# Eight residual and four normed tiles in borrowed buffers, expert weights requested in slots 36 to 40, fourteen cast experts: a decoder layer on eight cores

## What was changed

Residual tiles use a ring of eight: the four own buffers and the four `xn` buffers of incoming tiles, and each is loaded in slot 20 + i. Normed tiles use a ring of four: two own buffers and the two `hb` buffers. Tiles that land in borrowed buffers wait for their last use by the first norm; the waits for the buffer's own earlier contents reach back eight and four tiles. The weights of experts 0 and 1 and the down tile of expert 2 are requested in slots 36, 38 and 40, and gate/up of experts 2 and 3 right after mixing; before, 0 and 1 came after mixing and the others after the first gathers. VectorE's dispatch waits for no store at its start; the waits stand before the write of `oidx`, before the gate/up loads of experts 2 and 3 and before the clearing of `wov`. Fourteen experts are cast (4, 6, ..., 30) in slots 5 to 31, in place of thirteen (4, 6, ..., 22, 25, 27, 29) in slots 5 to 33. Several semaphores are reused with an offset.

```diff
--- before.py
+++ after.py
@@ -28,7 +28,7 @@
...
 NU = 32
-PC = [4, 6, 8, 10, 12, 14, 16, 18, 20, 22, 25, 27, 29]
+PC = [4, 6, 8, 10, 12, 14, 16, 18, 20, 22, 24, 26, 28, 30]
 LATE = []
...
@@ -182,6 +182,8 @@
...
         xr = [Z(D) for _ in range(4)]
+        xb = xr + xn
+        h2b = [Z(D, BF16) for _ in range(2)] + hb
         yT = [[Z(512, BF16) for _ in range(4)] for _ in range(2)]
...
@@ -191,7 +193,7 @@
...
         aT = [Z(512, BF16) for _ in range(3)]
-        xT = Z(D); h2b = [Z(D, BF16) for _ in range(2)]
+        xT = Z(D)
         junk = Z(D, BF16)
...
@@ -315,14 +317,14 @@
...
         xrL = [land(f"xrL{i}") for i in range(4)]
-        xsS = [land(f"xsS{i}") for i in range(4)]
-        h2S = [land(f"h2S{i}") for i in range(2)]
+        xsS = [land(f"xsS{i}") for i in range(8)]
+        h2S = [land(f"h2S{i}") for i in range(4)]
 
...
         wgucL = [land(f"wgucL{i}") for i in range(NWG)]
-        wgupL = [xsS[i].later(4) for i in range(NWG)]
+        wgupL = [xsS[i].later(2) for i in range(NWG)]
         wdcL = [land(f"wdcL{i}") for i in range(NWD)]
...
@@ -338,13 +340,13 @@
...
         zaL = [land(f"zaL{i}") for i in range(4)]
-        wpgL, wppL, gfinL = land("wpgL"), land("wppL"), land("gfinL")
-        p16L = [land(f"p16L{i}") for i in range(3)]
+        wpgL, wppL, gfinL = idL.later(1), woutL.later(1), colpL.later(1)
+        p16L = [wlxL.later(3), wlx2L.later(1), winL.later(2)]
         xtL = [xnL[g].later(8) for g in range(4)]
         ytL = [xrL[i].later(4) for i in range(4)]
-        outS = land("outS")
-
-        cast_slot = {5: [4], 9: [6], 13: [8], 16: [10], 18: [12], 20: [14], 22: [16], 24: [18], 26: [20], 28: [22], 30: [25], 31: [27], 33: [29]}
+        outS = laterL.later(6)
+
+        cast_slot = {5: [4], 9: [6], 13: [8], 16: [10], 18: [12], 20: [14], 21: [16], 23: [18], 24: [20], 25: [22], 27: [24], 28: [26], 30: [28], 31: [30]}
         SB, TB, VB, KB = (4, 5), 6, 7, 1
...
@@ -358,22 +360,27 @@
...
                 def load_r(i):
-                    if i >= 4:
-                        sp.wait_ge(*t_sq.at(i - 4))
-                        sp.wait_ge(*t_hb.at(2 * (i - 4) + 1))
-                        sp.wait_ge(*t_tf.at(2 * (i - 4) + 1))
-                        sp.wait_ge(*xsS[i % 4].at(i // 4 - 1))
+                    if i >= 8:
+                        sp.wait_ge(*t_sq.at(i - 8))
+                        sp.wait_ge(*t_hb.at(2 * (i - 8) + 1))
+                        sp.wait_ge(*t_tf.at(2 * (i - 8) + 1))
+                        sp.wait_ge(*xsS[i % 8].at(i // 8 - 1))
+                    elif i >= 4:
+                        sp.wait_ge(*n_hb.at(28 + i - 4))
+                        sp.wait_ge(*n_sq.at(28 + i - 4))
                     else:
                         sp.wait_ge(*c_act.at(3))
-                    sp.dma_start(out=xr[i % 4], in_=x_d[T_OWN + i * P:T_OWN + (i + 1) * P, :]).then_inc(*xrL[i % 4].do(i // 4))
+                    if i >= 4:
+                        sp.wait_ge(*xrL[i % 4].at(i // 4 - 1))
+                    sp.dma_start(out=xb[i % 8], in_=x_d[T_OWN + i * P:T_OWN + (i + 1) * P, :]).then_inc(*xrL[i % 4].do(i // 4))
 
...
                     sp.wait_ge(*o_xl.at(2 * i + 1))
-                    sp.dma_start(out=xs_d[i * P:(i + 1) * P, :], in_=xr[i % 4]).then_inc(*xsS[i % 4].do(i // 4))
+                    sp.dma_start(out=xs_d[i * P:(i + 1) * P, :], in_=xb[i % 8]).then_inc(*xsS[i % 8].do(i // 8))
 
...
                     sp.wait_ge(*t_hb.at(2 * i + 1))
-                    sp.dma_start(out=h2_d[i * P:(i + 1) * P, :], in_=h2b[i % 2]).then_inc(*h2S[i % 2].do(i // 2))
+                    sp.dma_start(out=h2_d[i * P:(i + 1) * P, :], in_=h2b[i % 4]).then_inc(*h2S[i % 4].do(i // 4))
 
...
@@ -395,8 +402,8 @@
...
                         store_x(s - 25)
-                    if 0 <= s - 22 < 16:
-                        load_r(s - 22)
+                    if 0 <= s - 20 < 16:
+                        load_r(s - 20)
                     if 0 <= s - 27 < 16:
...
@@ -635,7 +642,7 @@
...
                         cg = hf * 4 + c
-                        ins = pe.transpose(bank(b)[:, c * P:(c + 1) * P], xr[i % 4][:, cg * P:(cg + 1) * P], id32)
+                        ins = pe.transpose(bank(b)[:, c * P:(c + 1) * P], xb[i % 8][:, cg * P:(cg + 1) * P], id32)
                     ins.then_inc(*t_tf.do(2 * i + hf))
...
@@ -974,7 +981,7 @@
...
                         act.wait_ge(*t_hb.at(2 * (i - 4) + 1))
-                    act.activation(junk, xr[i % 4], AF.Square, accum_out=sst[i % 4][:, 0:1]).then_inc(*t_sq.do(i))
+                    act.activation(junk, xb[i % 8], AF.Square, accum_out=sst[i % 4][:, 0:1]).then_inc(*t_sq.do(i))
 
...
@@ -1300,7 +1307,7 @@
...
                     sl = slice(dh * 512, (dh + 1) * 512)
-                    dve.scalar_tensor_tensor(xr[i % 4][:, sl], bank(b), sso[i % 4][:, 2:3], xr[i % 4][:, sl], ALU.mult, ALU.add
+                    dve.scalar_tensor_tensor(xb[i % 8][:, sl], bank(b), sso[i % 4][:, 2:3], xb[i % 8][:, sl], ALU.mult, ALU.add
                                              ).then_inc(*o_xa.do(2 * i + dh))
...
@@ -1309,7 +1316,7 @@
...
                     sl = slice(dh * 512, (dh + 1) * 512)
-                    dve.scalar_tensor_tensor(xr[i % 4][:, sl], bank(b), rsl[(i // 4) % 2][:, i % 4:i % 4 + 1], xr[i % 4][:, sl], ALU.mult, ALU.add
+                    dve.scalar_tensor_tensor(xb[i % 8][:, sl], bank(b), rsl[(i // 4) % 2][:, i % 4:i % 4 + 1], xb[i % 8][:, sl], ALU.mult, ALU.add
                                              ).then_inc(*o_xl.do(2 * i + dh))
...
@@ -1325,11 +1332,13 @@
...
                     dve.wait_ge(*t_rs.at(i))
-                    if i >= 2:
-                        dve.wait_ge(*h2S[i % 2].at(i // 2 - 1))
+                    if i >= 4:
+                        dve.wait_ge(*h2S[i % 4].at(i // 4 - 1))
+                    elif i >= 2:
+                        dve.wait_ge(*n_tr.at(30 + i % 2))
                     for hf in range(2):
                         sl = slice(hf * 512, (hf + 1) * 512)
-                        dve.scalar_tensor_tensor(h2b[i % 2][:, sl], xr[i % 4][:, sl], sst[i % 4][:, 2:3], gbc2[:, sl], ALU.mult, ALU.mult
+                        dve.scalar_tensor_tensor(h2b[i % 4][:, sl], xb[i % 8][:, sl], sst[i % 4][:, 2:3], gbc2[:, sl], ALU.mult, ALU.mult
                                                  ).then_inc(*t_hb.do(2 * i + hf))
...
@@ -1484,7 +1493,7 @@
...
                 dve.wait_ge(*o_xl.at(31)); dve.wait_ge(*t_sq.at(15)); dve.wait_ge(*t_hb.at(31)); dve.wait_ge(*t_tf.at(31))
-                dve.wait_ge(*t_mr.at(15)); dve.wait_ge(*xsS[3].at(3)); dve.wait_ge(*h2S[0].at(7)); dve.wait_ge(*h2S[1].at(7)); dve.wait_ge(*t_lg.at(15))
+                dve.wait_ge(*t_mr.at(15)); dve.wait_ge(*t_lg.at(15))
                 dve.wait_ge(*r_rs.at(3)); dve.wait_ge(*o_as.at(15)); dve.wait_ge(*o_oL.at(31)); dve.wait_ge(*r_ss.at(3))
...
@@ -1608,6 +1617,10 @@
...
                 assert dn[0] - 1 == D_LAST, dn[0]
+                for k in range(4):
+                    dve.wait_ge(*xsS[k].at(1))
+                for k in range(4):
+                    dve.wait_ge(*h2S[k].at(3))
                 dve.tensor_copy(oidx[:, 0:NOVF], ebf).then_inc(*d_ov.do(0))
@@ -1834,6 +1847,14 @@
...
                         clear_gathers()
+                    if s == 36:
+                        load_gu(0)
+                        load_d(0)
+                    if s == 38:
+                        load_gu(1)
+                        load_d(1)
+                    if s == 40:
+                        load_d(2)
                     if 0 <= s + 1 < 3:
...
@@ -1863,16 +1884,17 @@
...
 
-                pool.wait_ge(*t_hb.at(31))
-                for E in range(2):
-                    load_gu(E)
-                    load_d(E)
+                for k in range(4, 8):
+                    pool.wait_ge(*t_tf.at(31)); pool.wait_ge(*t_sq.at(15)); pool.wait_ge(*t_hb.at(31)); pool.wait_ge(*xsS[k].at(1))
+                pool.wait_ge(*h2S[2].at(3)); pool.wait_ge(*h2S[3].at(3)); pool.wait_ge(*h2S[0].at(3)); pool.wait_ge(*h2S[1].at(3))
+                load_gu(2)
+                load_gu(3)
                 pool.wait_ge(*e_zero.at(3))
...
                     gather(i)
-                load_gu(2); load_d(2)
-                load_gu(3)
+                for k in range(4):
+                    pool.wait_ge(*xsS[k].at(1))
                 pool.memset(wov.bitcast(F32), 0.0).then_inc(*e_zero.do(4))
...
```

## The computation

```python
for i in range(DEPTH):                      # DEPTH = 1, D = 1024, 16384 tokens
    h = rmsnorm(x, g_mix[i]);  proj = h @ w_in[i]
    attn = sliding_window_attention(q, k, v, sinks[i])      # window 128
    lru = rg_lru(conv(lx)) * gelu(lg)                       # width 512, scan over positions
    mix = concat([rmsnorm(attn), rmsnorm(lru)])
    x = x + mix @ w_out[i]                                  # residual tiles, stored to xscr
    h2 = rmsnorm(x, g_ffn[i])                               # normed tiles, stored to h2scr
    # 4 groups x 8 experts; top-1 group, then top-2 experts in it; SwiGLU, width 512
    x = x + hierarchical_moe(h2, ..., w_gate, w_up, w_down) # 32 experts
    x = x + sigmoid(rmsnorm(x) @ w_ple_gate[i]) * (p[i] @ w_ple_proj[i])
return rmsnorm(x, g_final)
```

## The kernel as it stood

| | before |
|---|---|
| time, median of 3 | 1403.35 us (1401.46 to 1404.93) |
| profiled execution: span of the slowest core | 1416.4 us (cores 1390.4 to 1416.4) |
| PE busy | 1057.3 us, 75% |
| DVE / ACT / POOL busy | 692.4 / 675.4 / 596.9 us |
| mean granted TensorE clock, core 2 | 0.880 |
| DMA: software queue / hardware queue | 144.04 MB / 113.96 MB |
| casts to `wbf` (`wbf<-wall`) | 39 of 1024 KB, 28.6 us to landing |
| float32 expert loads (`sb_R<-wall`) | 57 of 1024 KB, 20.2 us to landing |

### Its profile

One profiled execution on the slowest core, in us unless ns is written; L12 is line 12 of the kernel. 1 busy time (PEld: TensorE's weight loads), 2 busy tenths in 40 slices (PEclk: granted clock), 3 DMA queues, 4 the chain that ended last, 5 costly groups with the idle time before them and its releaser, 6 DMA issues.

```text
span 1416.4 us, 25839 instructions; the slowest of 8 cores (1390.4 to 1416.4 us)
## 1 busy us (share of the span) xinstructions
PE 1057.3 (75%) x7783; PEld 702.4 (50%) x7882; DVE 692.4 (49%) x1228; ACT 675.4 (48%) x1105; POOL 596.9 (42%) x730
## 2 busy tenths in 40 slices
PE   2544567767888666827679999899997999484883
PEld 1212224434555444526457777677775767362331
DVE  1687778769989675564112222222221222114784
ACT  3767668867878564101223333333332333123673
POOL 6577674435442121204414444444443434011553
PEclk9666789889999987855989999999998999797997
DMA  8998899997778988384999999999999799948996
GB/s 171 185 137 140 145 146 132 129 155 127 119 134 140 133 150 163 134 137 90 210 222 222 225 229 228 243 207 225 223 173 219 200 243 210 227 132 286 259 291 194
DMA packets 75542, 259.67 MB, mean 183 GB/s; under 512 B 24072, under 2 KB 30984, under 8 KB 56080
## 3 DMA queue, kind: packets, MB, share of 16 engines
q0 software_dynamic: 48592, 144.04, 63.0%
q1 hardware_dynamic: 26816, 113.96, 25.4%
HBM read 432.78 MB, written 111.15 MB: 384 GB/s over the span
## 4 chain that ended last, share of the span: by engine, by line
PE 39%; DMA 24%; DVE 15%; issue 10%; ACT 5%; POOL 5%; DVEq 1%; ACTq 0%; POOLq 0%; SPq 0%
PE ps L767 17%; PE ps L784 9%; DMA sb_R<-wall,sb_R 7%; DMA yscr<-sb_R 6%; DMA h2scr<-sb_R 4%; DVE sb_R L1174 3%; PE ps L745 2%; DMA sb_R<-xin 2%; PE ps L830 2%; PE ps L485 2%; DMA sb_R<-w_in 2%; DVE sb_R L1270 2%; POOL sb_R L1702 1%; DMA sb_R<-ident 1%; DMA sb_R<-sb_R 1%
## 5 line engine op out<-in xcount | busy, mean ns | idle before, releaser
L767 PE MATMUL ps<-sb_R 128*128 128x256 bf16 x3008 | 356.1, 278 | 44.2 <-DMA sb_R<-wall,sb_R 41.2
L767 PEld LDWEIGHTS ps<-sb_R 128*128 128x128 bf16 x3008 | 298.1, 99 | 101.5 <-issue 46.0
L1862 POOL DMA_INDIRECT yscr<-sb_R x94 | 94.9, 1009 | 324.1 <-DVE sb_R L1627 312.2
L1619 DVE TENSOR_TENSOR sb_R<-sb_R,ps 128x512 bf16<-128x512 f32 x94 | 64.5, 688 | 310.7 <-PE ps L767 307.0
L784 PE MATMUL ps<-sb_R 128*128 128x512 bf16 x705 | 169.5, 381 | 21.6 <-DVE sb_R L1619 19.1
L1067 ACT ACTIVATE sb_R<-ps 128x512 f32<-128x512 f32 x94 | 56.1, 598 | 214.0 <-PE ps L767 213.2
L1627 DVE COPY sb_R<-ps 128x512 f32<-128x512 f32 x94 | 65.1, 692 | 183.1 <-PE ps L784 126.2
L1847 POOL DMA_INDIRECT sb_R<-h2scr,sb_R x94 | 97.4, 1036 | 73.9 <-DVE sb_R L1600 45.5
L1061 ACT COPY sb_R<-ps 128x1024 bf16<-128x1024 bf16 x94 | 90.6, 1015 | 74.7 <-PE ps L745 74.7
L1074 ACT COPY sb_R<-ps 128x512 f32<-128x512 f32 x94 | 55.8, 594 | 145.6 <-PE ps L784 102.8
L784 PEld LDWEIGHTS ps<-sb_R 128*128 128x128 bf16 x752 | 71.0, 97 | 90.0 <-issue 22.9
(11 more groups left out here) (249 smaller groups left out, 2013.2 us busy)
## 6 DMA issues: line engine op xcount, KB each, us to landing
sb_R<-wall POOLq DMA_DIRECT2D x57, 1024.0 KB, 20.2
wbf<-wall POOLq DMA_DIRECT2D x39, 1024.0 KB, 28.6
sb_R<-wbf SPq DMA_DIRECT2D x39, 1024.0 KB, 15.6
sb_R<-xin SPq DMA_DIRECT2D x48, 512.0 KB, 13.6
sb_R<-yscr SPq DMA_DIRECT2D x16, 1024.0 KB, 9.3
xscr<-sb_R SPq DMA_DIRECT2D x16, 512.0 KB, 13.0
sb_R<-xscr SPq DMA_DIRECT2D x16, 512.0 KB, 9.0
sb_R<-sb_R POOLq DMA_DIRECT2D x16, 512.0 KB, 9.0
```

Source lines behind the costliest of these rows:

```text
L767: ins = pe.matmul(bank(b)[:, q * 256:(q + 1) * 256], lhsT=w_[:, c, f * P:(f + 1) * P], rhs=hTs[s % 2][:, c, :], start=(c == 0), stop=(c == 7))
L1862: pool.indirect_dma_start(y_d, bass.IndirectOffsetOnAxis(ap=didx[:, blk:blk + 1], axis=0), Yb[k % NY], None, bounds_check=breg(2 * T_OWN - ...
```

## A guess before measuring

Limits in turn: residual-tile stalls in mixing, a serial VectorE chain in dispatch, late weights in the first expert steps. Sum: 1403 - 16 - 4 - 4 - 8 + 3 = 1374 us; range 1352 to 1395, 8 chances in 10.

## On the chip

Run time went down by 1.2%.

The changed kernel takes 1388.48 us (median of 4 runs, 1381.82 to 1392.45) against 1402.86 us before (1401.46 to 1404.93). The ratio is 0.9884, 95% interval 0.9855 to 0.9914. The forecast was 1374 us in a range of 1352 to 1395, so the direction was right and the gain is half of the forecast: 14.4 us in place of 29.

A forecast was written before the change was run, and what follows sets the result against it.

The forecast's parts named there:

- The overflow weights' wait of 20.0 us goes, minus 16 us: First expert steps: first overflow load, requested earlier, lands in about half of 42.62 us; most of PE's 20.0 us goes: -16 us.
- One cast more spares the experts 4 us: Expert stage: a fourteenth cast expert removes three float32 loads, cutting the other overflow-weight waits of 17.1 us: minus 4 us.
- Dispatch no longer waits 3.72 us for the last store, minus 4 us: Dispatch: its start no longer waits for the last store, 3.72 us on the chain: minus 4 us.
- Earlier requests and the ring give 8 us: Mixing: earlier residual requests and ring of eight cut VectorE's 22.3 us wait; PE's 14.8 us lies near the path: -8 us.
- Denser casts and one more cost 3 us: Mixing: one more cast and earlier casts load a DMA busy 0.83 of 300 to 500 us: plus 3 us.
- The prediction's case for the other side: Mixing: casts and slot 36-40 expert loads delay tiles and stores beyond the experts' gain; about 1410 us; slower by over 0.3%: 0.07.

## Afterwards

### Why the prediction was right in direction and half wrong in size

The main cause of the measured 14.4 us: the larger rings with the earlier requests (for residual tiles and for expert weights) gain about 40 us, and the new list of cast experts takes 23 us of it back. Putting the old list of thirteen casts back, all else as changed, gives 1365.6 us, 39.7 us less than the kernel before beside it (1405.25 us) and 23 us less than the changed kernel (1388.5 us). The new list alone, in the kernel before, gives 1434.5 us. In the traces the new list ends mixing 35 us later, and the experts regain 19 us.

The prediction had these two parts at about -28 us (-16, -4 and -8) and -1 us (-4 and +3). Both were off, the second by more and the other way, so the time came to lie inside the forecast range partly by luck: the miss on the casts alone, some 24 us, would have led from 1374 to 1398 us, outside it.

- *The overflow weights' wait of 20.0 us goes, minus 16 us: right.* PE's waits for overflow weights fell from 37.1 to 0.5 us in all. With the early requests for expert weights alone undone the kernel took 1405.6 us, 17.1 us more than changed, and a wait of 15.9 us was back. The DMA engines were indeed free in dispatch: their share from 640 to 660 us rose from 0.32 to 0.79. What the prediction did not see is that this gain needs the larger rings. With the new cast list but the old rings and the old request slots of residual tiles, the kernel took 1434.5 us without the early requests and 1432.7 us with them, and mixing ended at 636.2 and 664.7 us.
- *One cast more spares the experts 4 us: mechanism right, size off.* The stage from gather lists to last output took 577.9 us with the new list and 596.6 us with the old one, 18.7 us. In the changed kernel with the old list, PE waited 18.6 us for overflow weights between 640 and 1260 us; with the new list 0.5 us. The prediction had counted on only 4 of the 17.1 us of such waits that follow the longest one in the kernel before.
- *Dispatch no longer waits 3.72 us for the last store, minus 4 us: wrong.* From the last normed tile to dispatch the medians are 4.9 us before and 3.9 after. The chain named the store because it came last, but the last router matmul ran beside it. Instructions of the kernel before (start, duration, engine):

```profile
604.79 3.60 PE L649 MATMUL ps<-sb_R 128*128 128x36 f32 x16 [1.12 <-DVE sb_R L1319]
605.94 0.32 SPq L376 DMA_DIRECT2D h2scr<-sb_R  x1
...
608.57 0.26 DVE L1324 SCALAR_TENSOR_TENSOR sb_R<-ps,sb_R 128x36 f32<-128x36 f32 x1 [2.71 <-PE ps L649]
610.10 0.17 DVE L1489 TENSOR_SCALAR sb_R<-sb_R 128x8 f32<-128x8 f32 x1 [1.27 <-DMA h2scr<-sb_R]
```

  The store alone kept VectorE idle 1.27 us; without it VectorE is idle 0.5 us before the same instruction.
- *Earlier requests and the ring give 8 us: direction right, size too small.* The first residual addition came 8.9 us earlier, 285.0 for 293.9 us, and that is only the start. With the new cast list and no early expert loads, the kernel with old rings took 1434.5 us and the one with the large rings, the earlier residual requests and the new dispatch waits 1405.6 us, 29 us less. With the early loads the old rings and old request slots cost 44 us (1432.7 us). For the old cast list there is only an estimate: 39.7 us less the 17.1 us of the early requests leaves 22.6 us.
- *Denser casts and one more cost 3 us: this is the step that failed most.* With thirteen casts in the old slots mixing ended at 579.2 us, with the changed list at 614.3 us: 35 us, and 23 us of the whole time. The prediction read a DMA share of 0.83 between 300 and 500 us as room. The kernel before moved 12.61 MB on the cast queue between 285 and 450 us at a share of 0.599, 7.8 us of all 16 engines per MB. In the same 165 us the new list asks for 18 casts of 1.05 MB instead of 11. The seven more would need 57 us by that rate (an estimate), and only about 35 us were idle (0.599 and 0.189 busy). So a backlog was to be expected. From 285 to 450 us the cast queue and SyncE's queue then moved the same number of packets (2133 and 2130), a cast packet taking 1.02 us and one of SyncE's 0.21, and SyncE's queue, which carries residual tiles and stores, moved 7.33 MB instead of 9.45. A residual tile took 35.6 us to land instead of 7.1, its store 73.7 instead of 13.9. The large rings lengthen these landings too, as they let SyncE ask further ahead: with the new list in the kernel before, the two were 21.4 and 26.6 us.

The prediction's case for the other side, casts and early expert loads that delay mixing by more than the experts gain, was half true: the casts did delay it, by 35 us, while the early loads cost it only 2.9 us with the large rings (and 28.5 us with the old ones).

The Trainium skill, page "DMA: Bandwidth & Descriptors", section "Queues, rings and completion order", says that each DMA engine goes round its queue rows packet by packet. The trace agrees in the counts: 2133 and 2130 packets from 285 to 450 us in the changed kernel, where the cast queue had a backlog, and 1743 and 2804 in the kernel before, whose cast queue was busy 59.9% of that time. That the packets which the profile counts are those of the page is not shown.

Number or place of the casts? Two runs tell. Thirteen casts in the new, dense slots: mixing ends at 591.9 us and the kernel takes 1379.8 us. Fourteen spread to slot 35: 627.9 us and 1396.7 us. In mixing the number is the larger part (22 to 49 us, against 13 either way for the place). In the whole time the two cannot be ranked, as each depends on the other: the fourteenth cast costs 8.7 us in the dense slots and 31.1 in the old ones, the dense slots cost 14.2 us with thirteen casts and give 8.2 back with fourteen. The place counts by when the queue runs empty. From 550 to 600 us the cast queue moved 1.45 MB with fourteen dense casts and 5.82 MB with fourteen spread ones, which the expert loads of slots 36 to 40 then joined. My first reading, that density was the cause, fell with these runs.

What stays open: the rings with the old cast list were not run by themselves, nor were the dispatch change or the request slot of the residual tiles. How the gain divides between ring and slot is therefore not known. The stages account for 16 of the 23 us that the new cast list cost (35 less 19); 5 us more lie in dispatch and behind the experts (the medians of the core spans are 1377.2 and 1356.1 us), and the last 2 between the median core and the slowest.

### What to carry to other kernels

Before adding background transfers to a stage that looks DMA-idle by a few tenths, work out what one of them costs in time of all engines (share x stretch / MB moved), multiply by all that will newly fall into the stretch, those moved earlier among them, and compare it with the idle time of that stretch. Here the three transfers of one cast expert (25 us) would have fitted into the idle 35 us, but the seven more that the new list asked for in 165 us (57 us) did not. A backlog in one queue can hold back another queue that has a small share of the bytes: here SyncE's queue was held to 7.33 MB in 165 us, and its landings took five times as long as before. Ring depth decides what a change elsewhere is worth: the same early weight requests gained 17 us with the large rings and 2 us with the small ones. A store that the chain names last may hide another path of nearly the same end: look at what ran beside it before counting its whole length as gain.

### What the runs showed of the hardware

Two DMA queues with work waiting moved the same number of packets within 1% (2133 and 2130; 2129 and 2126; 2122 and 2116), although a packet of float32-to-bfloat16 casts from HBM to HBM carried 7.3 KB and held an engine for 1.02 us, and one of SyncE's carried 3.4 KB and held it for 0.21 us. Bytes in HBM-to-HBM casts were dear: 8.7 us of all 16 engines for each MB written (0.821 x 165 / 15.59) in the backlog, against 3.8 us for each MB of SyncE's queue in the same stretch (0.171 x 165 / 7.33).
